# First modulation in two halves of features, and neighbourhood attention with its values by channel

## The edit

The 2,048 columns of the first modulation are loaded in two halves of features: 512 columns of shift and 512 of scale each time, eight transfers of 512 KB a half, with the two slots of gate weights and the step's columns between them. Each half has its own products, copy, turn, bias and scale. Scale and shift are applied by ScalarE to the even tiles and by VectorE to the odd ones. TensorE sums the first four tiles of six of the eight gate results (a token chunk and a half of the columns each) ahead of the second half's modulation, and the other tiles after it. In the attention the values are the stationary operand and the turned weights the moving one, so that the result has channels on partitions, one head in each half of the partitions; the reciprocal sums are spread over the partitions by a small product with the identity, copied by VectorE, and multiplied in as the result is read. The turn of the output is gone.

```diff
-            for k in range(KT):
-                sy.dma_start(ada_first[k], ada_src[:, k, 0:ADA_COLS]).then_inc(ada_in[k], 16)
+            def first_half_in(h):
+                pieces = ada_src[:, :, 0:ADA_COLS].rearrange("p k (a n) -> p k a n", a=2)
+                for k in range(KT):
+                    sy.dma_start(ada_first[h][k], pieces[:, k, :, 512 * h:512 * h + 512]
+                                 ).then_inc(ada_in[h][k], 16)
+            first_half_in(0)
...
-                    sy.wait_ge(pe_done, at(PE, ("ada", 3 if s < 2 else KT - 1)))
+                    if s >= 3:
+                        sy.wait_ge(pe_done, at(PE, ("ada", 0, KT - 1)))
...
                 if s == 3:
+                    first_half_in(1)
                     sy.dma_start(rows, w["rows"]).then_inc(loaded, 16)
...
+            def first_tiles(h):
+                for k in range(KT):
+                    pe.wait_ge(ada_in[h][k], 16)
+                    for t in range(4):
+                        i = mm(bank[7][32 * t:32 * t + 2, 256 * h:256 * h + 256], csil[:, 0, k, :],
+                               ada_first[h][k][:, t // 2, 256 * (t % 2):256 * (t % 2) + 256],
+                               start=(k == 0), stop=(k == KT - 1), skip_group_check=True)
+                    i.then_inc(pe_done, did(PE, ("ada", h, k)))
+                pe.wait_ge(act_done, at(AC, ("first rows", h)))
+                pick = ident[0:98, :].rearrange("p (t c) -> p t c", c=32)[:, :, 0:2]
+                for q in range(2):
+                    i = mm(bank[6][:, 16 * h + 8 * q:16 * h + 8 * q + 8], first_rows[h][:, q * P:q * P + P], pick,
+                           start=True, stop=True, skip_group_check=True)
+                i.then_inc(pe_done, did(PE, ("first turned", h)))
...
+            def gate_part(half, c, ks):
+                ws = gate_and_dt if half else slot(first["zg"])
+                b = bank[DT_BANKS[c]][:, 0:272] if half else bank[2 + c][:, 0:256]
+                for k in ks:
+                    if c == 0 and half == 0:
+                        first_normed(k)
+                    i = mm(b, aT[:, k, c * P:c * P + P], ws[:, k, :], start=(k == 0), stop=(k == KT - 1),
+                           skip_group_check=True)
+                return i
...
+            early = [(0, 0), (0, 1), (0, 2), (0, 3), (1, 0), (1, 1)]
+            first_tiles(0)
+            full(first["zg"])
+            for half, c in early:
+                if (half, c) == (1, 0):
+                    full(first["zg"] + 1)
+                    full(first["dt"])
+                gate_part(half, c, range(0, 4))
+            first_tiles(1)
             for c in range(NCH):
+                i = gate_part(0, c, range(4, KT))
             i.then_inc(pe_done, did(PE, ("zg", 0), ("slot", first["zg"])))
             for c in range(NCH):
+                i = gate_part(1, c, range(0 if c >= 2 else 4, KT))
...
             def values(u):
                 j, qt = NA_UNITS[u]
+                o = P * (u % 2)
+                pe.wait_ge(vec_done, at(VE, ("r1", u)))
                 if u:
-                    pe.wait_ge(vec_done, at(VE, ("otok", u - 1)))
+                    pe.wait_ge(vec_done, at(VE, ("r1 out", u - 1)))
+                for q in range(2):
+                    i = mm(bank[7][HD * q:HD * q + HD, o:o + P], rsum[:, u, q:q + 1].broadcast_to([P, HD]), ident,
+                           start=True, stop=True, skip_group_check=True)
+                i.then_inc(pe_done, did(PE, ("r1 spread", u)))
                 for q in range(2):
                     pe.wait_ge(act_done, at(AC, ("pt1", u, q)))
-                    hd, o = 2 * j + q, 128 * (u % 2) + 64 * q
-                    for m in range(NCH):
-                        i = mm(bank[6][:, o:o + HD], pt[u % 2][q][:, m, :], v1[:, m, hd * HD:hd * HD + HD],
-                               start=(m == 0), stop=(m == NCH - 1), skip_group_check=True)
+                if u:
+                    pe.wait_ge(vec_done, at(VE, ("o1", u - 1)))
+                for m in range(NCH):
+                    for q in range(2):
+                        hd = 2 * j + q
+                        i = mm(bank[6][HD * q:HD * q + HD, o:o + P], v1[:, m, hd * HD:hd * HD + HD],
+                               pt[u % 2][q][:, m, :], start=(m == 0), stop=(m == NCH - 1), skip_group_check=True)
                 i.then_inc(pe_done, did(PE, ("o1", u)))
-            def outputs_turned(u):
...
+            def first_applied(h):
+                ac.wait_ge(pe_done, at(PE, ("ada", h, KT - 1)))
+                copy(("first rows", h), first_rows[h], bank[7][0:98, 256 * h:256 * h + 256])
+                ac.wait_ge(vec_done, at(VE, ("first gs", h)))
+                for k in (4 * h, 4 * h + 2):
+                    for s in range(2):
+                        act(aT[:, k, SEQS[s]], aT[:, k, SEQS[s]], ACT.Identity, bias=mod(0, 0, 0, k, s),
+                            scale=gs[:, 0, k, s:s + 1]).then_inc(act_done, did(AC, ("norm", 0, k, s)))
...
+            def first_out(h):
+                ve.wait_ge(pe_done, at(PE, ("first turned", h)))
...
+                for k in (4 * h + 1, 4 * h + 3):
+                    for s in range(2):
+                        V.tensor_scalar(aT[:, k, SEQS[s]], aT[:, k, SEQS[s]], gs[:, 0, k, s:s + 1],
+                                        mod(0, 0, 0, k, s), ALU.mult, ALU.add
+                                        ).then_inc(vec_done, did(VE, ("norm out", 0, k, s)))
...
             def output(u):
+                ve.wait_ge(pe_done, at(PE, ("r1 spread", u)))
+                op(("r1 out", u), V.tensor_copy(rspread[:, o:o + P], bank[7][:, o:o + P]))
                 ve.wait_ge(pe_done, at(PE, ("o1", u)))
-                V.tensor_tensor(cut(otok[:, qt, :], j * P, 2, HD), cut(bank[6], 128 * (u % 2), 2, HD),
-                                wide(rsum[:, u, :][:, :, None], 2, HD), ALU.mult
-                                ).then_inc(vec_done, did(VE, ("otok", u)))
-            def output_turned(u):
...
+                V.tensor_tensor(o1[:, j, qt * P:qt * P + P], bank[6][:, o:o + P], rspread[:, o:o + P], ALU.mult
+                                ).then_inc(vec_done, did(VE, ("o1", u)))
```

More of the change, by code:

```diff
@@ L305, in build @@
         more_in = sem("more_in")
-        ada_in = [sem(f"ada_in{k}") for k in range(KT)]
+        ada_in = [[sem(f"ada_in{h}_{k}") for k in range(KT)] for h in range(2)]
         ada_more = sem("ada_more")
@@ L339, in build @@
         ada_rows = ring_t[0:98, 16384:16896]
-        ada_first = [ring_t[:, ADA_COLS * k:ADA_COLS * k + ADA_COLS] for k in range(KT)]
+        first_rows = [arena[0:98, 8256 + 256 * h:8512 + 256 * h] for h in range(2)]
+        ada_first = [[cut(ring_t, 8448 + 1024 * k, 2, 512) for k in range(KT)],
+                     [cut(mix_t, 1024 * k, 2, 512) for k in range(4)] +
+                     [cut(arena, 4160 + 1024 * k, 2, 512) for k in range(4)]]
         ada_pair = cut(h_t, 0, 2, ADA_COLS)
@@ L431, in build @@
         negmax, esum, rsum = (cut(small, 32 * i, 16, 2) for i in range(3))
-        otok, o1 = cut(a_t, 0, 2, D), cut(a_t, 2048, KT, TL)
+        rspread, o1 = a_t[:, 0:256], cut(a_t, 2048, KT, TL)
         NA_UNITS = [(j, qt) for j in range(KT) for qt in range(2)]
@@ L726, in _, with first_normed @@
             pe.wait_ge(act_done, at(AC, ("cond", 3)))
[L727 to L732, removed]
-            for c in range(NCH):
[L734 to L738, removed]
+            def gate_part(half, c, ks):
[7 more added lines that the diff above has]
+                return i
+            def first_normed(k):
+                for s in range(2):
+                    if k % 2:
+                        pe.wait_ge(vec_done, at(VE, ("norm out", 0, k, s)))
+                    else:
+                        pe.wait_ge(act_done, at(AC, ("norm", 0, k, s)))
+            early = [(0, 0), (0, 1), (0, 2), (0, 3), (1, 0), (1, 1)]
[7 more added lines that the diff above has]
+            first_tiles(1)
+            for c in range(NCH):
+                i = gate_part(0, c, range(4, KT))
             i.then_inc(pe_done, did(PE, ("zg", 0), ("slot", first["zg"])))
-            full(first["zg"] + 1)
-            full(first["dt"])
             for c in range(NCH):
-                for k in range(KT):
-                    i = mm(bank[DT_BANKS[c]][:, 0:272], aT[:, k, c * P:c * P + P], gate_and_dt[:, k, :],
-                           start=(k == 0), stop=(k == KT - 1))
+                i = gate_part(1, c, range(0 if c >= 2 else 4, KT))
                 i.then_inc(pe_done, did(PE, ("zg dt", c), *([("slot", first["zg"] + 1), ("slot", first["dt"])]
@@ L1234, in values @@
                 j, qt = NA_UNITS[u]
+                o = P * (u % 2)
+                pe.wait_ge(vec_done, at(VE, ("r1", u)))
                 if u:
-                    pe.wait_ge(vec_done, at(VE, ("otok", u - 1)))
+                    pe.wait_ge(vec_done, at(VE, ("r1 out", u - 1)))
[3 more added lines that the diff above has]
```

(50 more changed lines are left out.)

## The computation

```python
m_lat = jnp.split((silu(c) @ w_ada[i] + b_ada[i])[:, None, :], 6, axis=-1)   # m_ctx alike, from c_ctx
a_lat = _modulate(_rms_norm(h_lat, norm_mix[i]), m_lat[0], m_lat[1])         # h * (1 + scale) + shift
z = a @ w_in                                      # in the mixer; its gate columns zg are 512 wide
...
s_lat = jnp.einsum('bjqhd,bjkhd->bhjqk', q_blk, k_blk) + bias                # 16 heads of 64
s_lat = jnp.where(mask, s_lat, -jnp.inf)
s_ctx = jnp.einsum('bjqhd,bkhd->bhjqk', q_blk, kc)
p = jax.nn.softmax(jnp.concatenate([s_lat, s_ctx], axis=-1), axis=-1)
o = einsum('bhjqk,bjkhd->bjqhd', p[..., :n_lat], v_blk) + einsum('bhjqk,bkhd->bjqhd', p[..., n_lat:], vc)
o_lat = o.reshape(b, t, d_model) @ w_out
```

## Where the time went without the edit

| | before |
|---|---|
| median of 3 runs | 3051.2 us (3049.75 to 3051.92) |
| the profiled execution | 3050.71 us, span 3048.9 us |
| TensorE (matmul) busy | 2942.7 us, 97% |
| VectorE busy | 1315.5 us, 43% |
| ScalarE busy | 542.1 us, 18% |
| mean granted TensorE clock | 0.987 |
| data moved | 551.01 MB, mean 181 GB/s |

### One profiled run, no edit

The page is one execution under the profiler, slowest core; times in us unless marked ns, Lnnn a source line. Parts: engine busy times, 40 slices in busy tenths (PEclk is TensorE's granted clock), DMA queues, the critical chain, the costliest instruction groups (busy, mean ns, idle before and its releaser), DMA issues.

```text
span 3048.9 us, 50476 instructions
## 1 busy us (share of the span) xinstructions
PE 2942.7 (97%) x21420; PEld 1937.8 (64%) x21420; DVE 1315.5 (43%) x3019; ACT 542.1 (18%) x1206; POOL 14.0 (0%) x13
## 2 busy tenths in 40 slices
PE   7999999998999999999899999999999899999998
PEld 4454799983444444567754555544568678877887
DVE  1668888876999887404321111111121432023211
ACT  2214333322211111214300000000011310022000
POOL 0001000000000000000000000000000000000000
PEclk9999999999999999999899999999999999999999
DMA  8241001005676875320299999999962235522451
GB/s 282 91 159 55 1 1 43 1 20 172 216 248 215 261 224 190 124 97 1 114 342 387 379 372 372 374 396 383 378 238 97 83 99 153 148 83 70 152 152 56
DMA packets 351379, 551.01 MB, mean 181 GB/s; under 512 B 14304, under 2 KB 292192, under 8 KB 347840
## 3 DMA queue, kind: packets, MB, share of 16 engines
q1 hardware_dynamic: 351168, 547.89, 51.2%
HBM read 546.80 MB, written 1.05 MB: 180 GB/s over the span
## 4 chain that ended last, share of the span: by engine, by line
PE 92%; DVE 4%; ACT 2%; DMA 1%; issue 0%; SPq 0%; ACTq 0%; DVEq 0%
PE bank L685 16%; PE bank L1374 15%; PE bank L1166 8%; PE bank L1390 8%; PE bank L1567 7%; PE bank L968 7%; PE bank L1180 5%; PE bank L764 3%; PE bank L644 3%; PE bank L1207 2%; PE bank L1111 2%; DVE mix L2155 1%; PE bank L952 1%; PE bank L756 1%; PE bank L1241 1%; PE bank L1322 1%
## 5 line engine op out<-in xcount | busy, mean ns | idle before, releaser
L685 PE MATMUL bank<-a,ring 128*128 128x256 f32 (+1 forms) x1792 | 448.4, 412 | 9.4 <-DVE a L2090 6.6
L2155 DVE SCALAR_TENSOR_TENSOR mix<-arena,csil,mix 128x256 f32<-128x256 f32 x1008 | 402.3, 482 | 30.9 <-ACT mix L1670 30.8
L685 PEld LDWEIGHTS bank<-a,ring 128*128 128x128 f32 x1792 | 339.4, 191 | 115.3 <-issue 62.8
L1374 PE MATMUL bank<-ring,arena 128*32 128x352 f32 x5376 | 402.1, 459 | 1.7 <-DVE small L2694 1.7
L1374 PEld LDWEIGHTS bank<-ring,arena 128*32 128x32 f32 x5376 | 179.7, 110 | 218.9 <-issue 194.9
L1166 PE MATMUL bank<-a,ring 128*128 128x512 f32 x704 | 307.5, 596 | 6.8 <-ACT a L1666 6.8
L1166 PEld LDWEIGHTS bank<-a,ring 128*128 128x128 f32 x704 | 133.2, 191 | 179.7 <-issue 177.8
L1567 PE MATMUL bank<-arena,ring 128*128 128x256 f32 x1024 | 223.5, 379 | 2.0 <-DVE arena L2878 2.0
L1390 PE MATMUL bank<-ring,arena 128*32 128x256 f32 x3840 | 213.3, 379 | 0.0
L1567 PEld LDWEIGHTS bank<-arena,ring 128*128 128x128 f32 x1024 | 194.4, 190 | 29.1 <-DVE arena L2878 2.8
L2761 DVE TENSOR_TENSOR arena<-arena,bank 128x352 f32<-128x352 f32 x48 | 25.0, 521 | 433.7 <-ACT arena L1944 433.7
(11 more groups left out here) (423 smaller groups left out, 3184.0 us busy)
## 6 DMA issues: line engine op xcount, KB each, us to landing
ring<-in_moe_w SPq DMA_DIRECT2D x224, 704.0 KB, 9.2
ring<-in_moe_w SPq DMA_DIRECT2D x160, 512.0 KB, 6.4
ring<-in_mlp_w SPq DMA_DIRECT2D x64, 1024.0 KB, 5.5
arena<-in_ada_w SPq DMA_DIRECT2D x96, 512.0 KB, 3.7
arena<-in_w_ada SPq DMA_DIRECT2D x48, 512.0 KB, 3.6
ring<-in_ffn_w SPq DMA_DIRECT2D x22, 1024.0 KB, 7.9
arena<-in_moe_w SPq DMA_DIRECT2D x32, 704.0 KB, 10.0
h<-in_w_ada SPq DMA_DIRECT2D x8, 2048.0 KB, 7.6
```

The costliest lines, as they stand in the source:

```text
L685: i = mm(bank[b][:, 0:n], ws[:, k, t * P:t * P + P], rhs[:, k, sl], start=(k == 0), stop=(k == KT - 1))
L1374: i = mm(b[32 * t:32 * t + 32, 0:PART], ac_[:, g, 32 * k:32 * k + 32], by_tile(ws[i_], t), start=(k == 0), stop=(k == KT - 1), skip_group_ ...
L2155: ins = V.scalar_tensor_tensor(dst, x, cond, dst, ALU.mult, ALU.add)
```

## On the chip

New time over old: 0.997, so close to no change.

The changed kernel takes 3042.67 us (median of 15 runs, 3040.04 to 3045.70) against 3051.92 us for the kernel before, timed beside it (15 runs, 3049.75 to 3054.94): 9.25 us less, a ratio of 0.997 with a 95% interval of 0.9962 to 0.9977. Its profiled execution took 3042.01 us, with a span of 3040.2 us against 3048.9 us.

A forecast was written before the change was run, and what follows sets the result against it. TensorE was taken to set the time in most of front and attention. Front near zero, attention 0.33 us over 15 units (5 us) plus about 2 us of tail: together 7 us, giving 3044.5 us, range 3040 to 3050.

The forecast's parts named there:

- The front comes out even: Front, first modulation and gate product: gains and costs of halving the transfer sum to near zero, 2 us either way.
- an earlier start: Front: the gate product starts near 32.2, some 4.5 us earlier, held back by VectorE's normalizing multiplies until 30.51.
- the second half's modulation products: Front: these now run behind the early gate products instead of under the transfer, costing about 3.4 us.
- a stall behind them: Front: a stall of about 2.8 us for copying, turning and scaling the second half's modulation.
- a start at half clock: Front: the low granted clock, formerly under the pacing by ScalarE's applies, now costs some 2 us.
- the wait for scale and shift: Front: with eight applies on each of two engines, some 4 us of pacing of the gate product shrink to 2.
- The values get cheaper by halves side by side: Attention: 64-column loads into alternate halves take 0.07 to 0.09 us each, 1.1 to 1.4 us for 16 instead of 1.73.
- The spread: Attention: spreading the reciprocals over the partitions costs 0.25 to 0.35 us a unit, while the output turn's 0.12 goes.
- TensorE would need 3.6 us a unit, and the chain through the other engines little more: Attention: TensorE falls from 3.93 to about 3.6 us a unit; ScalarE's and VectorE's chain fits with little slack.
- The tail: End of the attention: two serial turns vanish, saving about 2 us.
- The stated way to the slower side: Halves do not overlap, values stay 1.73, spread adds 0.3 a unit, front loses 2 us: about 3056 us; slower, chance 0.04.

## Afterwards

### Why the prediction was right in its total and its cause, and where single terms missed

**Main cause.** The 9.25 us come from the attention. With the attention changed alone the kernel took 3042.47 us, with the front changed alone 3051.67 us, and the kernel before 3051.93 us. Between profiles that had the same granted clock at the attention's opening, the attention's stretch fell from 69.01 to 61.60 us (the lower level, front as before) and from 68.24 to 60.77 us (the higher level, front as changed): 7.4 and 7.5 us, where 7 us were forecast. What lies between these and the 9.25 us of the medians is not located; the interval of the measured difference, 7.0 to 11.6 us, takes in both. The total of 3044.5 us was forecast 1.8 us too high, with the measured 3042.67 us inside its range. (7 us off the 3051.2 us before would have been 3044.2 us.)

**The front comes out even: held, but its terms did not add up to it.** The forecast weighed an earlier start (4.5 us) and 2 us less waiting for scale and shift against the second half's modulation products (3.4 us), a stall behind them (2.8 us) and a start at half clock (2 us). It called that near zero; the terms sum to 1.7 us slower. In the trace the product started 5.4 us earlier, the second half's products took 3.61 us and the stall for copy, turn and scales 2.82 us. The mis-sized term is the wait for scale and shift: the two stretches of the product took 12.77 and 18.26 us, 31.0 us in all, where the same instructions at full clock and without waits take some 28.5 us (an estimate from 0.216 us each with 256 moving columns and 0.229 us with 272). So waits and low clock together cost 2.5 us in place of the 4 us forecast; the first four microseconds, at a granted clock of 0.50, account for some 2 us of it. Before, the same instructions took 32.5 us, some 4 us more than without waits. The end moved by 0.4 us, from 69.18 to 68.74 us, less than the 2.5 us by which it scatters between profiles. Work that had been hidden under a transfer now stands in TensorE's queue between two parts of the product.

**The values get cheaper by halves side by side: held, with the size off.** Forecast were 1.1 to 1.4 us for the 16 instructions; they took 0.87 us, half of the 1.73 us before. That is 0.054 us each, as much as four groups of 32 columns reach with 256 moving columns. In the trace one instruction of each half starts within 0.01 us of the other, and the pairs come every 0.11 us. With the two heads one after the other the 16 took 1.36 us: within a head they still came every 0.11 us, and the second head began beside the fifth of the first head's eight. With no overlap at all 16 would take about 1.75 us (an estimate), so the whole cut is the overlap. The Trainium skill, TensorEngine Tiling (Array Packing), under When to Use Tiling, advises just this swap with two column tiles where the moving operand has 64 columns or fewer; the trace agrees, 1.73 us against 0.87 us.

**The spread: slightly dearer.** It was put at 0.25 to 0.35 us a unit and took 0.37 us.

**TensorE would need 3.6 us a unit, and the chain through the other engines little more: this step failed.** TensorE's own work is 3.32 us, not 3.6. What set the unit was the other limit: scores, VectorE's adds and maxima, ScalarE's exponentials and a copy of turned weights queued behind them, 7.07 us for two units, 3.53 us each. The forecast named that chain, but as one that fits with little slack under TensorE's 3.6 us. With nothing changed but ScalarE's order, copies ahead of exponentials, a unit took 3.32 us and the kernel 3037.37 us. So the term that was mis-sized is TensorE's work, through the values, and what the unit gained by it stopped at the chain's 3.53 us. That 3.6 us came close to 3.53 us is in part luck: another limit set it than the sum it was worked out from. The same page of the Trainium skill, TensorEngine Tiling (Array Packing), under PSUM Bottleneck, says that tiling speeds up TensorE but not reading the accumulators, and that after a fourfold speedup this copy may become the limit. Here the value products went twice as fast, and the copy out of the accumulators was the last link before the turns; it was its place behind the exponentials that counted, as its own part of the 7.07 us is 0.50 us.

**The tail: held.** Behind the last turns of weights the stretch to the next layer's mean fell from 6.66 to 4.46 us, 2.2 us, where about 2 us were forecast.

**The stated way to the slower side** had two parts: that the halves do not overlap, and that the front loses at low clock. The first did not come, as the 0.87 us show; of the second the low clock was paid (some 2 us, already in the sum), but the front as a whole did not lose.

### What to carry to other kernels

Where the moving operand is narrow and the result has to be turned afterwards, swap the operands, so that the result comes out the right way round, and alternate the column halves in program order: the order alone was worth 0.49 us in 1.36 us here, and the swap without the halves side by side would have gained nothing on the products. When one engine's share of a software pipeline shrinks, sum the longest chain over two turns of the loop through the other engines, including what stands ahead in each queue: here a copy queued behind exponentials kept 0.21 us a unit. Splitting a transfer to start early gains only what isn't put back into the same engine's queue later: a start 5.4 us earlier left 0.4 us, which is within the scatter.

### What the runs showed of the hardware that was not expected

Value instructions with 64 stationary and 128 moving columns come every 0.11 us within one column half; with 128 stationary and 64 moving columns they came every 0.108 us before (16 in 1.73 us). So twice the moving columns with half the stationary ones cost nothing here, and two halves at once do twice the work. The halves do not keep to the program's order between them: with one head's eight instructions ahead of the other's eight, the second head's first instruction started before the first head's sixth (1407.54 and 1407.64 us in the timeline of that kernel).

The granted clock at the attention's opening differs from profile to profile, each of one execution. The windows of the kernel before and of the changed one, in that order (us, busy of PE, PEld, DVE, ACT and POOL with instructions, granted clock, DMA share, GB/s):

```profile
1400.00:1403.00 3.00, 2.85 (x18) 2.58 (x17) 2.12 (x5) 1.86 (x5) 0.00 (x0) 0.64 0.00 0
```

```profile
1400.00:1403.00 3.00, 2.66 (x30) 2.21 (x32) 2.20 (x7) 2.56 (x8) 0.00 (x0) 1.00 0.02 5
```

The eight turns there took 1.90 us at the lower clock and 1.11 us at the higher, with the same instructions ahead of them, in which TensorE waits for VectorE and ScalarE between the first scores and the first turns. It is not the attention's change: the low level was also there with the changed attention alone (1.94 us), and absent with the front alone (1.12 us). So 0.8 us of the 8.2 us that the two traces show in the attention is the clock's, and not the change's. The total goes with the clock, too: of ten executions with the front changed alone, three at a mean granted clock of 0.990 took 3046.69 to 3047.23 us and seven at 0.986 to 0.989 took 3050.39 to 3053.26 us.
